# The core's own rows of x by transposes on TensorE, and the down projection as two panels of column halves

**Trace summary.** How to read it: one execution, slowest core, us unless ns; L and a number is a source line. 1 busy time by engine, 2 the same in 40 slices (tenths; PEclk the granted TensorE clock), 3 DMA queues, 4 the chain that set the end, 5 groups by cost and what they waited for, 6 DMA issues and landing times.

```text
span 240.5 us, 3883 instructions; the slowest of 8 cores (237.7 to 240.5 us)
## 1 busy us (share of the span) xinstructions
PE 223.9 (93%) x1320; PEld 132.8 (55%) x1321; DVE 101.5 (42%) x273; ACT 69.1 (29%) x136; POOL 10.7 (4%) x36
## 2 busy tenths in 40 slices
PE   7699999999999999998999999999999999987654
PEld 7589888533958888344438887555333334422110
DVE  3378887577799972176542221141131211101001
ACT  4469310737754233295111223100110100000000
POOL 6730000000000000000000000000000000000000
PEclk9999999999999999999999999999999999999999
DMA  5999999999999999999999999999999999999941
GB/s 131 285 319 339 342 337 345 344 330 343 339 323 304 334 341 335 347 335 346 345 326 345 349 335 339 334 316 345 328 344 328 341 331 342 332 341 338 342 170 45
DMA packets 12403, 76.58 MB, mean 318 GB/s; under 512 B 1376, under 2 KB 1760, under 8 KB 4960
## 3 DMA queue, kind: packets, MB, share of 16 engines
q1 hardware_dynamic: 12384, 76.34, 94.6%
HBM read 76.07 MB, written 0.26 MB: 317 GB/s over the span
## 4 chain that ended last, share of the span: by engine, by line
PE 47%; DMA 31%; SPq 14%; ACT 3%; issue 2%; DVE 1%; DVEq 0%; ACTq 0%
DMA ring<-in_weights 27%; PE PS L942 23%; PE PS L988 15%; SPq L394 14%; DMA x_all<-in_x_T 5%; PE PS L999 4%; ACT pm L560 1%; ACT pw L564 1%; PE PS L1225 1%; PE PS L1194 1%; PE PS L1235 1%; ACT whi L476 1%; DVE pw L835 0%; PE PS L1159 0%; PE PS L1170 0%
## 5 line engine op out<-in xcount | busy, mean ns | idle before, releaser
L989 PE MATMUL PS<-ring,hO 128*64 128x512 f32 (+1 forms) x176 | 73.1, 567 | 0.0
L988 PE MATMUL PS<-ring,hO 128*64 128x512 f32 (+1 forms) x176 | 73.1, 567 | 0.0
L988 PEld LDWEIGHTS PS<-ring,hO 128*64 128x64 f32 x176 | 23.1, 137 | 40.7 <-issue 40.5
L942 PE MATMUL PS<-whi,hT_h 128*128 128x512 f32 (+2 forms) x144 | 39.0, 365 | 3.0 <-ACT whi L476 2.9
L942 PE MATMUL PS<-ring_lo,hT_h 128*128 128x512 f32 (+2 forms) x144 | 37.6, 356 | 0.0
L942 PE MATMUL PS<-whi,hT_l 128*128 128x512 f32 (+2 forms) x144 | 37.5, 355 | 0.0
L476 ACT ACTIVATE whi<-ring 128x512 fp32r<-128x512 f32 (+2 forms) x40 | 20.4, 541 | 32.1 <-PE PS L942 23.7
L942 PEld LDWEIGHTS PS<-whi,hT_h 128*128 128x128 f32 x144 | 24.6, 189 | 8.2 <-issue 5.1
L654 DVE TENSOR_TENSOR ring_lo<-ring,whi 128x512 fp32r<-128x512 f32 (+2 forms) x40 | 22.6, 594 | 12.8 <-ACT whi L476 12.1
L942 PEld LDWEIGHTS PS<-ring_lo,hT_h 128*128 128x128 f32 x144 | 25.3, 188 | 4.2 <-issue 0.3
L942 PEld LDWEIGHTS PS<-whi,hT_l 128*128 128x128 f32 x144 | 25.4, 188 | 3.8
(11 more groups left out here) (266 smaller groups left out, 235.7 us busy)
## 6 DMA issues: line engine op xcount, KB each, us to landing
ring<-in_weights SPq DMA_DIRECT2D x58, 1024.0 KB, 23.8
ring<-in_weights SPq DMA_DIRECT2D x12, 768.0 KB, 28.1
ring<-in_weights SPq DMA_DIRECT2D x4, 512.0 KB, 13.4
ring<-in_weights SPq DMA_DIRECT2D x4, 272.0 KB, 8.0
x_all<-in_x_T SPq DMA_DIRECT2D x2, 512.0 KB, 7.4
x_all<-in_x_T SPq DMA_DIRECT2D x1, 768.0 KB, 11.3
x_all<-in_x_head SPq DMA_DIRECT2D x1, 264.0 KB, 3.0
x_ab<-in_x_own SPq DMA_DIRECT2D x1, 256.0 KB, 15.2
```

What stands on the lines that cost most here:

```text
L942: return mm(PS[:, KV_BANK[name][j], c0:c0 + w], (hT_l if part == 1 else hT_h)[:, k, rows], weights_, start=k == 0 and part == 0 and not (s ...
L988: mm(PS[0:OWN, BANK[name], 0:a], lhs, slot_of(name, k, 0, a), start=k == 0, stop=k == kt - 1)
L989: mm(PS[OWN:P, BANK[name], 0:a], lhs, slot_of(name, k, a, w), start=k == 0, stop=k == kt - 1).then_inc(pe_steps, 1)
```

**Starting point.**

| quantity | value |
|---|---|
| time, median of 3 (lowest to highest) | 240.49 us (240.29 to 241.28) |
| the profiled execution's own time; span of its slowest core (core 6) | 242.03 us; 240.5 us |
| spans of the eight cores | 237.7 to 240.5 us |
| TensorE matmuls busy | 223.9 us, 93% of the span |
| VectorE; ScalarE busy | 101.5 us; 69.1 us |
| bytes moved by DMA | 76.58 MB, mean 318 GB/s |
| DMA busy, rate at 40 to 60 us | 1.01, 341 GB/s |
| at 60 to 80 us | 0.99, 324 GB/s |
| at 100 to 120 us | 1.00, 344 GB/s |
| at 140 to 160 us | 0.99, 336 GB/s |
| at 180 to 200 us | 0.99, 334 GB/s |
| at 200 to 220 us | 1.00, 338 GB/s |
| at 220 to 230 us | 0.99, 336 GB/s |
| granted TensorE clock | 1.00 in nearly all stretches |
| chain that ended last | TensorE 47%, DMA 31%, SyncE's queue 14% |

**Computes.**

```python
def reference(x, positions, attn_norm, w_in, ..., w_out, ffn_norm, w_ffn_gate, w_ffn_up, w_ffn_down):
    cos, sin = rope_tables(positions, HEAD_DIM, x.dtype)
    h = rms_norm(x, attn_norm)
    x = x + hybrid_mixer(h, cos, sin, w_in, ..., w_out)
    h = rms_norm(x, ffn_norm)
    x = x + (silu(h @ w_ffn_gate) * (h @ w_ffn_up)) @ w_ffn_down
    return x

def hybrid_mixer(h, ...):
    # one projection h @ w_in, split into the inputs of three causal token mixers and three gates
    y_a = sliding_window_attention(qa, ka, va, sinks)      # window of 128 keys
    y_b = moba_attention(qb, kb, vb)                       # blocks of 256 keys, top 3 of the past ones
    y_c = gla_attention(qg, kg, vg, log_alpha)             # gated linear attention
    merged = g[0] * (y_a @ w_branch_swa) + g[1] * (y_b @ w_branch_moba) + g[2] * (y_c @ w_branch_gla)
    return merged @ w_out
```

**Modification.** The load of the own rows and its argument are gone. While the `kb` panel begins, TensorE transposes pieces of `xT` into free columns of four PSUM banks, and ScalarE copies them into `x_ab`. The panel `down` is replaced by `down0` and `down1`, each with half of the left and half of the right columns; their chunks have four row tiles of 512 columns, and the last four of `down1` have 2, 2, 1 and 1. The first half of the output is added and stored after `down0`, the second after `down1`. `kva` and `x_ab` change places in the layout of SBUF.

```diff
 FW = [512, 512, FH - 1024]
 for _i, _w in enumerate(FW):
     PANELS += [(f"fg{_i}", K, 2 * _w, 0, 2), (f"fu{_i}", K, 2 * _w, 0, 2)]
-PANELS += [("down", FK, 1024, 0, 2)]
+PANELS += [("down0", FK, 512, 0, 4), ("down1", FK, 512, 0, (4, 4, 4, 4, 2, 2, 1, 1))]
 
 CHUNK = 8192
 
...
     ALL_SLOTS += 1
 
 
+def pieces(kt, per):
+
+    sizes = per if isinstance(per, tuple) else [min(per, kt - k) for k in range(0, kt, per)]
+    first = [sum(sizes[:n]) for n in range(len(sizes))]
+    return list(zip(first, sizes))
+
+
 CHUNKS = []
 AT = {}
 STEP = {}
...
 CHUNK_STEP = []
 _n = _off = 0
 for _name, _kt, _w, _blocks, _per in PANELS:
+    _starts = dict(pieces(_kt, _per))
     for _k in range(_kt):
-        if _k % _per == 0:
-            _cols = min(_per, _kt - _k) * _w
+        if _k in _starts:
+            _first, _cols = _k, _starts[_k] * _w
             CHUNKS.append((_off, _cols))
             CHUNK_STEP.append(0)
             _off += P * _cols
-        AT[_name, _k] = (len(CHUNKS) - 1, (_k % _per) * _w)
+        AT[_name, _k] = (len(CHUNKS) - 1, (_k - _first) * _w)
         if _k == _kt - 1 and _blocks:
             for _t in range(_blocks):
                 _n += 1
...
 Q_FG, Q_GQ, Q_GKB, Q_GKA, Q_SINK, Q_GLAG, NS = 0, 8, 72, 136, 200, 204, 208
 
 
-def build_layer(nc, x_head, x_T, x_own, small_in, weights, out):
+def build_layer(nc, x_head, x_T, small_in, weights, out):
     ctx = ExitStack()
     with ctx:
         def sem(name):
...
         st = at("st", [P, 2, GDV], F32, R_KGA + 1024)
         kT = small("kT", [P, PAIRS, S])
 
-        x_ab = at("x_ab", [P, 512], F32, off[0])
-        kva = small("kva", [P, 2, 2 * P])
+        kva = at("kva", [P, 2, 2 * P], F32, R_VB + 6144)
+        x_ab = small("x_ab", [P, 512])
         R_KAT = off[0]
         kaT = small("kaT", [P, WIN])
 
...
         xT_landed = [sem(f"xT_landed{n}") for n in range(len(X_PIECES))]
         small_landed = sem("small_landed")
         r_ready, r2_ready = sem("r_ready"), sem("r2_ready")
-        own_landed = sem("own_landed")
+        x_own_T, x_own_out = sem("x_own_T"), sem("x_own_out")
         out_landed = [sem(f"out_landed{n}") for n in range(2)]
         pe_steps = sem("pe_steps")
         hi_done, lo_done = sem("hi_done"), sem("lo_done")
...
         block = ctx.enter_context(nc.Block())
 
         BANK = {"q": 0, "gate0": 1, "gate1": 0, "rqg": 4, "gate2": 0, "br0": 4, "br2": 3, "br1": 7, "out": 3,
-                "fg0": 4, "fu0": 5, "fg1": 6, "fu1": 7, "fg2": 0, "fu2": 1, "down": 4}
+                "fg0": 4, "fu0": 5, "fg1": 6, "fu1": 7, "fg2": 0, "fu2": 1, "down0": 4, "down1": 5}
 
         KV_BANK = {"kga": (0, 1, 2, 3), "kb": (4, 5, 6, 7), "kva": (0, 0), "vg": (6, 7, 1, 5), "vb": (6, 7, 1, 5)}
         PM_BANK = (6, 7, 1, 5)
...
                 if dep != AT_ONCE:
 
                     sp_.wait_ge(pe_steps, CHUNK_STEP[dep])
-                if dep == AT["vb", 0][0] and PLACE[i - 1][2] != dep:
-
-                    sp_.dma_start(x_ab[:, :], x_own).then_inc(own_landed, 16)
                 src = bass.AP(weights.tensor, first, [[cols, P], [1, cols]])
                 sp_.dma_start(ring[s][:, 0:cols], src).then_inc(w_landed[s], 16)
                 if i + 1 < len(X_PIECES):
...
                 round_hi(steps("kga")[k:k + 1])
 
             for k in range(K):
+                if k == 4:
+                    act.wait_ge(x_own_T, 1)
+                    A(x_ab[:, :].rearrange("p (j n) -> p j n", j=4), PS[:, 0:4, 3 * P:4 * P], ACT.Copy).then_inc(x_own_out, 1)
                 if k % 2 == 0:
                     round_hi(steps("kb")[k // 2:k // 2 + 1])
                 sq = sq_a[:, k, :] if k < K // 2 else sq_b[:, k - K // 2, :]
...
                 link(V.scalar_tensor_tensor(qf[:, c], tg[1][:, c], 1.0, half_whole("br1", n), ALU.add, ALU.mult))
                 V.tensor_tensor(mrg[:, c], mrg[:, c], qf[:, c], ALU.add).then_inc(merged, 1)
 
-            dve.wait_ge(own_landed, 16)
+            dve.wait_ge(x_own_out, 1)
             dve.wait_ge(m_T, 2)
             for n, c in enumerate(COLS):
                 V.tensor_tensor(x_ab[:, c], x_ab[:, c], half_whole("out", n), ALU.add).then_inc(x2_ready, 1)
...
                     last = V.tensor_copy(aT[:, 11 * h + 4 * g:11 * h + 4 * g + n, :], PS[:, 2 + g % 2, 0:w]
                                          .rearrange("p (k h n) -> p k h n", h=2, n=OWN)[:, :, h, :])
                 last.then_inc(f_out, 1)
-            dve.wait_ge(pe_steps, DONE["down", 0])
-            for c in COLS:
-                V.tensor_tensor(x_ab[:, c], x_ab[:, c], PS[:, BANK["down"], c], ALU.add).then_inc(y_final, 1)
+            for n, c in enumerate(COLS):
+                dve.wait_ge(pe_steps, DONE[f"down{n}", 0])
+                V.tensor_tensor(x_ab[:, c], x_ab[:, c], PS[:, BANK[f"down{n}"], 0:256], ALU.add).then_inc(y_final, 1)
 
         @block.tensor
         def _(pe):
...
                 mm(PS[:, 7, 0:P], ones[:, :], ones[:, :], start=True, stop=True)
             kv_panel("kga", range(T), rows_hi=hT_hi, rows_lo=hT_lo)
 
+            def own_rows_T():
+
+                pe.wait_ge(consts, 1)
+                for j in range(4):
+                    tr(PS[:, j, 3 * P:4 * P], xT[:, 4 + j, PAST - OWN:S], ident[:, :])
+                    last = tr(PS[0:OWN, j, 3 * P:4 * P], xT[:, j, PAST:S], ident[:, :])
+                last.then_inc(x_own_T, 1)
+
             def sums_of_squares(k):
 
+                if k == 0:
+                    own_rows_T()
                 if k != 5:
                     return
+                pe.wait_ge(x_own_out, 1)
                 pe.wait_ge(sq_added, 1)
                 for t in range(T):
                     mm(PS[:, 0, KGA_W + t:KGA_W + t + 1], sq_a[:, 0, t * P:(t + 1) * P], ones[:, 0:1], start=True,
...
                 if k == 16:
                     pe.wait_ge(f_out, 3)
 
-            pair_panel("down", OrderedRows(aT, DOWN_ORDER), kt=FK, ready=hidden_ready)
+            pair_panel("down0", OrderedRows(aT, DOWN_ORDER), kt=FK, ready=hidden_ready)
+            pair_panel("down1", OrderedRows(aT, DOWN_ORDER), kt=FK)
 
 
 class OrderedRows:
...
             rows = m.reshape(K, P, F)[HALVES_ORDER].reshape(D, F)
             panel[f"{n}{g}"] = np.concatenate([rows[:, c:c + w], rows[:, FH + c:FH + c + w]], 1)
         c += w
+    rows = w_down.reshape(FK, P, D)[DOWN_ORDER].reshape(F, D)
+    for n, c in enumerate(COLS):
+        panel[f"down{n}"] = np.concatenate([rows[:, c], rows[:, 512 + c.start:512 + c.stop]], 1)
     parts = []
     for name, kt, w, _, per in PANELS:
-        for k in range(0, kt, per):
-            n = min(per, kt - k)
+        for k, n in pieces(kt, per):
             parts.append(panel[name][k * P:(k + n) * P].reshape(n, P, w).transpose(1, 0, 2).reshape(-1))
     return np.concatenate(parts)
 
```

More of the change, by code:

```diff
@@ L1335, in stream @@
         "out": w_out.reshape(K, P, D)[HALVES_ORDER].reshape(D, D),
-        "down": w_down.reshape(FK, P, D)[DOWN_ORDER].reshape(F, D),
-    }
+            }
     for b in range(3):
@@ L1360, in arg @@
         return nc.dram_tensor(name, shape, dt, kind=kind).ap()
-    build_layer(nc, arg("in_x_head", [P, HEAD + S]), arg("in_x_T", [(K - 1) * P * S]), arg("in_x_own", [P, 512]),
+    build_layer(nc, arg("in_x_head", [P, HEAD + S]), arg("in_x_T", [(K - 1) * P * S]),
                 arg("in_small", [P, NS + GK]), arg("in_weights", [STREAM]), arg("out", [P, 512], kind="ExternalOutput"))
@@ L1401 @@
             "in_x_head": a(head), "in_x_T": np.concatenate(pieces),
-            "in_x_own": a(x[own].reshape(OWN, 2, 512).transpose(1, 0, 2).reshape(P, 512)),
             "in_small": np.concatenate([packed, w_alpha], 1), "in_weights": weights})
```

**Predicted.** The weight stream was taken as the bound: 240.49 - 0.78 - 1.3 - 0.4 + 0.1 = 238.1 us, stated as 238.2 because the slowest of eight cores sets the time; range 237.0 to 239.6 us, 8 times in 10.

**Effect.** Change in run time: -0.86%.

| | before | with the change |
|---|---|---|
| time, median (lowest to highest) | 240.55 us (240.29 to 241.28, 5 executions) | 238.39 us (238.33 to 238.56, 5 executions) |
| ratio | 1 | 0.9914, 95% interval 0.9894 to 0.9934 |
| spans of the cores, profiled execution | 237.7 to 240.5 us | 235.1 to 236.9 us |
| DMA bytes | 76.58 MB | 76.34 MB |
| TensorE matmuls busy | 223.9 us | 225.7 us |

The kernel is 2.16 us faster; the interval of the ratio allows 1.6 to 2.5 us. The profiled execution of before took 242.03 us, 1.5 us over its median, so that comparing the two traces alone overstates the gain: the means of their eight core spans are 238.91 and 236.13 us. Some executions of any of these kernels, the one before included, show one or both dies at a lower granted clock and take 6 to 13% longer, and every time and ratio here is of the others.

What follows compares the result with a forecast made beforehand.

Steps and rivals of the forecast that it cites:

- a removed load of 256 KB: Mid-stream load of the core's own rows: without it every later weight chunk lands 0.78 us earlier.
- Two pairs of 256 columns instead of four of 512: Matmuls after the last weights land: two pairs at 0.21 us replace four at 0.43 us, saving 1.3 us.
- the forecast's 2.05 us: Tail before the change: from the last chunk's landing at about 235.47 us to VectorE's start at 237.52.
- The first half's addition and store: Kernel end: done before the last piece lands, leaving one addition and one store behind it, about 0.4 us saved.
- Eight transposes: Early TensorE work added for the own rows: about 1.5 us, scaled from two transposes taking 0.37 us.
- the 6.9 us: TensorE's wait for weights in the down projection before the change, taken as slack to absorb the transposes' 1.5 us.
- The strongest way to end slower: Transposes and their copy wait delay TensorE over 3 us; late slots pause the stream, ending near 241.8 us; slower 0.04.
- the 2.4 us: The forecast's gain for the whole kernel, which a pause of the weight stream would give back.
- Three more chunks with shorter packets: Weight stream: the added chunks, with shorter packets, cost perhaps 0.1 us.
- the two terms at the end: Behind the last landing: fewer, narrower matmul pairs save 1.3 us; the first half's earlier addition and store save 0.4 us.

**Why the prediction was right.**

The forecast was 238.2 us with a range of 237.0 to 239.6, and 238.39 us were measured. The main cause of the measured gain of 2.16 us is the shorter end behind the last weights: from the last weights to the start of VectorE's additions the mean core took 2.18 us before and 0.92 after, and from there to its end 3.06 and 2.67 us. The second cause is a weight stream shorter by 256 KB. Each part was run by itself. With the transposed own rows alone the mean core span (the mean of the eight cores' spans over all executions) fell by 0.67 us, with the two panels alone by 1.40 us, together 2.07 us. The whole change took 2.37 us off the mean core span, timed apart from these two, and the difference of 0.30 us is not clear of their scatter.

Point by point:

- **The stream sets when the last weights land, so that a removed load of 256 KB is worth its bytes, 0.78 us.** Right. Alone it gave 0.67 us of mean span (ratio 0.997, 0.9949 to 0.9992), and nothing behind the last landing changed on seven of the eight cores (on the eighth the granted clock was low there).
- **Two pairs of 256 columns instead of four of 512 stand behind the last landing, 1.3 us less.** Right, 1.26 us (2.18 to 0.92; the forecast's 2.05 us counts from TensorE's start, 0.13 us behind the landing). It was right only because of the way the panel's end is cut. With column halves but chunks of four row tiles to the end (and two in the last), the gap was 1.8 us on most cores: on core 0 the last two transfers were complete only 1.26 us apart, TensorE needs 1.72 us for the four tiles of the first of them, and it was still behind when the last one came. The prediction looked at the last piece alone; the pieces before it must be small too. Small pieces alone, with the panel undivided, took the gap to 1.32 us.
- **The first half's addition and store are out of the way, 0.4 us less.** Right, 3.06 to 2.67 us, and 2.56 us with the two panels alone. Small pieces without the halves left this stretch at 3.05 us.
- **Eight transposes cost about 1.5 us of TensorE.** Twice too much. The price was taken from two transposes on the chain of waits, 0.37 us, which probably includes part of the time until the second result can be used. In a row they start 0.11 us apart, and the eight took 0.79 us.
- **They come out of the 6.9 us that TensorE waited for weights in the down projection.** Right in its outcome: without the transposes the kernel took the same time (ratio 0.9913 against 0.9914). But the wrong slack was read. What limits a delay early on is how far the stream is ahead of TensorE at about 100 us. With 24 more transposes, 2.6 us of TensorE, the kernel was 1.2 us slower than with the change, although 1.5 us of waits were left in the down projection. The stream lost its time on four cores only, where the DMA share at 100 to 105 us was 0.66, 0.79, 0.81 and 0.92; these are the cores whose granted clock at 10 to 17 us was 0.51 to 0.76, before the transposes began. The four cores at clock 1.00 did the same transposes and kept a share of 0.97 or more.
- **The strongest way to end slower: TensorE held back by over 3 us while the ring is full, so that the stream pauses; the end near 241.8 us.** The mechanism is the one that the 24 more transposes showed, and the limit was well placed. One matmul behind that stretch started at 112.4 to 114.3 us with the change; with the 24 more it started at 115.4 to 115.7 us on the cores that kept their share and at 116.7 to 119.0 us on those that lost it. The price is wrong by its own sum: giving back the 2.4 us ends at 240.5 us, and no term stands for the other 1.3.
- **Three more chunks with shorter packets cost perhaps 0.1 us.** Not resolved, and the prediction gave no row for it. The two panels alone gave 1.40 us of mean span, where the two terms at the end sum to 1.65 us in the change and to 1.76 us in the trace of the two panels alone; the rest is of the size of the scatter of the landings.

The Trainium skill (TensorE: Matmul & The Clock Gate, Part 4: PE-mode transpose) gives about 275 ns for a 128x128 transpose in a kernel's context. The trace agrees with it as the length of one, 272 to 273 ns; as the price of one in a row it would be more than twice the 0.11 us that the trace shows, since they overlap.

What stays open: with the two panels alone the median fell by 0.8 us, less than the mean core span says. The slowest core of an execution carries the scatter of the landings. One part of it goes with the granted clock: in 8 of those 10 executions the slowest core was one whose mean granted clock was below 0.997, and such cores had a mean span of 237.5 us, the others 236.8. Why the clock falls on some cores and not on others, and what scatters the landings beside it, these runs do not show.

**What to carry to other kernels.**

When a stream of weights sets the end, list what stands between the last landing and the last instruction, and shrink each: the piece that lands last, the pieces just before it (the engine must not be behind when the last one comes), and the additions and stores that an earlier half can have done. Here a load in the middle of a saturated stream cost its bytes at the end, and making its content on an engine that waits for the stream anyway was free. But judge how much work such an engine can take by the DMA share in the stretch where the ring is full and no slot comes free, not by its waits at the end, and look at the cores whose clock was lowered early: they have used up part of that room already.

**What the runs showed of the hardware.**

The store of the first half travels behind the weights. It was issued at 220.69 us on core 1, and its last landing event came at 233.45 us, 0.35 us after that of the last weights (233.10 us); on all eight cores it was 0.33 to 0.36 us after them. The second store took 2.0 us. The landing times of both, from the view of the tile `out` after the change:

```profile
L406 SPq DMA_DIRECT2D out<-x_ab x2: 344/344/344, 220.7 to 234.6; - x2
...
DMA to landing us min/median/max: 2.0/7.4/12.8
```

This is in line with what the Trainium skill says (DMA: Bandwidth & Descriptors, Queues, rings and completion order), that each DMA engine consumes the descriptors of a ring in order. Here it costs nothing that shows, as all weights had been issued before; had anything waited for this store, it would have waited 12.8 us.

At the end of the stream transfers become complete in quick succession: on core 1 the last four pieces, 512, 512, 256 and 256 KB, were complete at 230.56, 231.79, 232.43 and 233.10 us. A transfer is complete with the slowest of its 16 parts, and the DMA rate of a core had been falling for some microseconds by then. Even so a 256 KB piece takes 0.64 to 0.67 us there, more than the 0.43 us that TensorE needs for it.

The granted clock of a single core can be low for a few microseconds in an execution whose other cores keep 1.00, and what this costs depends on where it falls. Early on, at 10 to 17 us, it was harmless in the change: cores 1, 2 and 6 had 0.76 to 0.78 there, and their weights still landed among the others' (231.4 to 233.1 us). In the last row tiles it is paid in full: 3.51 us instead of 1.8 from the last weights to the addition, with the last panel in pieces of four row tiles to the end.
